# A hybrid mLSTM / Fourier / pooling backbone on eight cores: the first Fourier step's results stay in SBUF, and the modulation sums are reordered

## The chip, the cores and the metric

The kernel runs on the 8 cores of one Trainium2 chip. Every core does the same program on its own window of the token grid and nothing is exchanged between cores. The metric is the device time of one execution in microseconds, that of the slowest core; three executions of the kernel before gave a median of 1000.64 us. An execution of it was also profiled on every core, and the trace shown here is that of core 0, the slowest.

## The reference, cut to what matters

Two layers are computed. The change touches only the start of layer 0: the modulated norm of the input and the 2-D Fourier mixer.

```python
mod_x = jax.nn.silu(c) @ ada_w[l] + ada_b[l]             # c: (1, 1024), ada_w[l]: (1024, 3072)
shift_x, scale_x, gate_x = jnp.split(mod_x[:, None, :], 3, axis=-1)
hx = _rmsnorm(x, norm_g[l]) * (1 + scale_x) + shift_x    # x: (1, 1024 tokens, 1024 channels)
...                                                      # the same for 256 context tokens with c_ctx
def _fourier_mix(u, fw):                                 # u = hx @ win[:, 5*D:6*D], 4 groups of 256 channels
    ug = u.astype(f32).reshape(B, T, N_GROUPS_B, GROUP_B)
    y = jnp.fft.fft2(ug, axes=(1, 3), norm='ortho').real # over tokens and over a group's channels
    return jnp.einsum('btgc,gcd->btgd', y, fw.astype(f32)).reshape(B, T, D_B)
```

The rest of layer 0 (a bidirectional mLSTM of 4 heads, gates, an output projection) and all of layer 1 (pooling mixer) follow and are the same in both kernels.

## The kernel before

**Precision.** Every large product is made of three passes on TensorE (`three`, L841): a float32 operand is split into a rounded high part (a ScalarE copy) and a low part, the difference (a `tensor_tensor` subtract on GpSimd or VectorE), and high x high, high x low and low x high are summed.

**Start of layer 0.** The Fourier transform over 1024 tokens is taken before the input projection, since both are linear, and in two steps, 1024 = 64 x 16. The tokens come in eight tiles of 128 (`x_raw`), tile `i` holding the residues 2i and 2i+1 modulo 16. For each tile: sum of squares (ScalarE, `squares`), normalising (VectorE, `normalise`), high and low part, then the *first step* on TensorE (`("dft", i)`, six matmuls of 512 columns with the table `tab1`), which gives 96 rows: 2 residues x 24 window columns (23 used) x real and imaginary. VectorE copies them from PSUM to `st1[i % 3]` (`first_step`). The tile is also transposed into `hx` (`("tr", i)`, then `turned`). The eight tiles are followed by two context tiles, which are only normalised and transposed.

**The way from the first step to the second.** The second step needs, for four window columns at a time (`g`, six such groups, in the order `G_ORDER` = 1, 3, 4, 5, 0, 2), the rows of all 16 residues together. Before, ScalarE's DMA queue writes each `st1` to a scratch in DRAM as two DMAs of 48 rows x 4 KB (`spill`, L1312); SyncE's queue waits for all 16 (L625) and loads one tile `v_raw` per group (`load_spilled`, L602), three ahead and three later. Each `v_raw` is split (`v_split` on ScalarE, GpSimd or VectorE for the low part) and goes through the *second step* (`("st2", g)`, 24 matmuls of 128 columns with `tab2`). VectorE multiplies the result by the gain 1 + scale (`xh_t`, L1783), for two of the groups adds a shift term, and the result is split once more into `xh_hi` (ScalarE, L1358) and `xh_lo` (VectorE, L1764).

**The modulation.** The scale is the sum over eight blocks of `ada_w` (numbers 0 to 7) in plain float32 (`ada_block`, L862), the shift the sum over eight more (8 to 15), split in high and low parts (`ada_split`, L870). Each block is a load of 512 KB. There are 10 buffers `ada_buf`, so the last six loads stand behind the first three `v_raw` on SyncE's queue. On TensorE the scale's row is transposed after the first second-step group, shift blocks 8 and 9 come after the second, and blocks 10 to 15 ahead of the fourth; the shift's row (`("mods",)`) is transposed after the fourth.

**What follows.** `mix` (L924) makes the channel transform of a group from `ccs` and `fw`; then the projection `("wu", m)` of the transformed tokens starts, which waits for all six groups (`pe.wait_ge(xh_low, FG)`, L988). From there TensorE works through projections, scores and so on to the end.

**Order and queues.** The order is written by hand: each engine has one instruction list, and semaphores connect them. PSUM is handed out in rings (`Ring`, L145 is its wait): `RT` over three pairs of banks for the start, `RA` over all four. DMAs of SyncE run through one queue in the order of issue, those of ScalarE through another.

Of the kernel before, what the change touches and what calls it, by code (L numbers as in the profile page):

```python
# [162 lines left out]
def program(nc, vec_in, x_tok, ctx_tok, win_tok, ada_w, tiles, fourier_w, xw_in, scale_in, fg_in, ada_b1, tab_ident, tab1_in,  # L163
# [15 lines left out]
    with ExitStack() as stack:  # L179
# [68 lines left out]

        r = Region(KV, KV_END)
        x_raw = [r(f"x_raw{i}", [P, D]) for i in range(10)]  # L250
        tab1 = [r(f"tab1_{i}", [P, FB // 2, DFT_M], F32 if i == 0 else F32R) for i in range(3)]
        second = r.at
        x_hi, x_lo = [], []
        for i in range(2):
            x_hi.append(r(f"x_hi{i}", [P, D], F32R))
            x_lo.append(r(f"x_lo{i}", [P, D], F32R))
        st1 = [r(f"st1_{i}", [DFT_M, D]) for i in range(3)]
        hx = at("hx", [P, KB, TA], F32, HR + size([P, KB, TA]))
        r = Region(HR, HR + size([P, KB, TA]))
        mod_row = r("mod_row", [4, D])  # L260
        v_hi = [r(f"v_hi{i}", [P, D], F32R) for i in range(2)]
        v_lo = [r(f"v_lo{i}", [P, D], F32R) for i in range(2)]


        NB_ADA = 10
        IN_HR = NB_ADA - 2 * RING + 1
        ada_at = [r.at + i * size([P, D]) for i in range(IN_HR)] + [HR - (i + 2) * size([P, D]) for i in range(2 * RING - 1)]
        r.at += IN_HR * size([P, D])
# [4 lines left out]
        HIGH_FROM = 6  # L273
        ada_hi = [r(f"ada_hi{i}", [P, D], F32R) for i in range(2)]
        ada_hi += [at(f"ada_hi{2 + i}", [P, D], F32R, ada_at[HIGH_FROM + i]) for i in range(2)]
        ada_hi.append(at("ada_hi4", [P, D], F32R, HR - size([P, D])))
        NB_HI = len(ada_hi)
        sq_junk = at("sq_junk", [P, D], F32, HR - size([P, D]))

        r = Region(KV, KV + size([P, KB, 2, NW]) * 2)  # L280
        xh_hi = r("xh_hi", [P, KB, 2, NW], F32R)
        xh_lo = r("xh_lo", [P, KB, 2, NW], F32R)
        r = Region(second, KV_END)
        v_raw = [r(f"v_raw{i}", [P, D]) for i in range(3)]
        xh_t = [r(f"xh_t{i}", [P, 256, C4]) for i in range(2)]
        after_t = r.at
        fw = [r(f"fw{i}", [P, 2, DH]) for i in range(2)]
        ccs = r("ccs", [P, 2, 2, DH])
        yb_out = r("yb_out", [P, 2, NW])
        r = Region(second, after_t)  # L290
# [3 lines left out]
        cf_lo = r("cf_lo", [P, 2, 2, DH], F32R)  # L294
        h_t = at("h_t", [P, TA], F32, spare)

        r = Region(KV + 2 * (size([P, 2, TA]) + size([P, NCH, DH])), KV_END)
        g_i, g_f, g_e, g_b, g_g, g_s, g_n, g_m = [r(f"g_{n}", [64, TA]) for n in "ifebgsnm"]
# [97 lines left out]
        st1_dram = nc.dram_tensor("st1_scratch", [FG * C4 * 2 * FB, D], F32)  # L396
# [170 lines left out]
        def _(sp):  # L567
# [23 lines left out]
            def load_x(i):  # L591
                sp.dma_start(x_raw[i][:], x_tok[i] if i < NCX else ctx_tok[i - NCX]).then_inc(x_landed[i], 16)
# [680 lines left out]
        def _(act):  # L1273
# [52 lines left out]
            for i in range(NCX):  # L1326
# [9 lines left out]
                if i:  # L1336
                    spill(i - 1)
# [1066 lines left out]
```

## Time and profile before

| what | value |
|---|---|
| median of 3 runs (lowest, highest) | 1000.64 us (999.07, 1025.36) |
| the profiled execution | 997.99 us |
| span of its slowest core (core 0) | 996.4 us; the others 986.8 to 995.0 |
| mean granted TensorE clock, core 0 | 0.958 of full |
| busy: PE, PEld, DVE, ACT, POOL | 89%, 77%, 63%, 38%, 39% of the span |
| DMA | 126.69 MB, of it 117.86 on SyncE's queue |

PE is TensorE's matmuls, PEld its weight loads, DVE VectorE, ACT ScalarE, POOL GpSimd, SP SyncE; a name with q (ACTq, SPq) is the engine's instruction queue. The span runs from the first instruction to the last, and 1.6 us of the execution lie around it. A granted clock of 1.00 is 2.4 GHz and one of 0.50 is 1.2 GHz.

### The profile page before, as it was taken

The numbers are of one execution on the slowest core, as the hardware profiler recorded it, in microseconds if no ns is written. First come the engines' busy times: TensorE is split into PE (matmuls) and PEld (weight loads), VectorE is DVE, ScalarE is ACT, GpSimd is POOL, SyncE is SP. The second block draws the span as 40 slices with busy tenths as digits, with TensorE's granted clock in tenths as the row PEclk, the third lists the DMA queues.
The fourth block names the chain that finished last, engine by engine and source line by source line (L and its number), as shares of the span: only waits on it lengthen the run. The fifth ranks groups of instructions, "written<-read, shape, count | busy, mean of one in ns | idle before, by whom it ended". The sixth has DMA issues, their size and how long they took to land.

```text
span 996.4 us, 14096 instructions; the slowest of 8 cores (986.8 to 996.4 us)
## 1 busy us (share of the span) xinstructions
PE 885.4 (89%) x4970; PEld 771.2 (77%) x4970; DVE 623.2 (63%) x699; ACT 378.5 (38%) x487; POOL 392.2 (39%) x222
## 2 busy tenths in 40 slices
PE   3797999999999999999999979979879997875865
PEld 2457999988889899999967858748649996864754
DVE  4668454357732271611466877787886857899985
ACT  6673333232125222313551721713621333652552
POOL 2424222210030440306463282472552665953652
PEclk9996999999999999999999999999999997987888
DMA  9884122223102443156510421422405654853661
GB/s 280 285 273 125 54 70 72 85 100 106 43 24 86 109 76 76 44 172 198 177 53 22 149 85 44 149 82 77 154 22 175 213 177 169 275 165 112 222 220 63
DMA packets 45101, 126.69 MB, mean 127 GB/s; under 512 B 12408, under 2 KB 16376, under 8 KB 44648
## 3 DMA queue, kind: packets, MB, share of 16 engines
q1 hardware_dynamic: 35112, 117.86, 36.6%
q10 hardware_dynamic: 9920, 7.93, 3.4%
q8 instruction: 41, 0.67, 0.3%
q14 instruction: 28, 0.23, 0.1%
HBM read 115.81 MB, written 9.96 MB: 126 GB/s over the span
## 4 chain that ended last, share of the span: by engine, by line
PE 51%; DVE 23%; DVEq 7%; ACT 5%; issue 5%; DMA 4%; ACTq 1%; POOL 1%; SPq 1%; POOLq 0%
PE ps L843 15%; PE ps L844 14%; PE ps L845 14%; PE ps L1121 3%; DVE acc L1678 3%; DVE w_lo L495 2%; DVEq L2010 2%; PE ps L1128 2%; DVEq L2172 1%; DMA ada_buf<-in_ada_w 1%; DVE pool_b L2200 1%; DMA ada<-in_ada_w 1%; DVE p_buf L2009 1%; PE ps L932 1%; DVE dn L2029 1%
## 5 line engine op out<-in xcount | busy, mean ns | idle before, releaser
L495 POOL TENSOR_TENSOR w_lo<-w_raw,w_hi 128x1024 fp32r<-128x1024 f32 x107 | 274.4, 2573 | 408.3 <-ACT w_hi L1280 404.1
L1280 ACT ACTIVATE w_hi<-w_raw 128x1024 fp32r<-128x1024 f32 x129 | 134.9, 1055 | 97.8 <-PE ps L845 60.3
L843 PE MATMUL ps<-h_hi,w_hi 128*128 128x512 f32 (+4 forms) x344 | 116.0, 337 | 5.6 <-POOL h_lo L834 3.8
L844 PE MATMUL ps<-h_lo,w_hi 128*128 128x512 f32 (+4 forms) x344 | 115.7, 336 | 0.0
L845 PE MATMUL ps<-h_hi,w_lo 128*128 128x512 f32 (+4 forms) x344 | 115.4, 336 | 0.0
L1121 PE MATMUL ps<-p_buf,v_tok 128*128 128x368 f32 (+7 forms) x320 | 79.4, 395 | 28.7 <-DVEq L2085 28.5
L1121 PEld LDWEIGHTS ps<-p_buf,v_tok 128*128 128x128 f32 x320 | 54.9, 198 | 58.8 <-issue 44.3
L843 PE MATMUL ps<-w_hi,h_hi 128*128 128x256 f32 x320 | 91.5, 286 | 0.0
L844 PE MATMUL ps<-w_lo,h_hi 128*128 128x256 f32 x320 | 91.3, 285 | 0.0
L845 PE MATMUL ps<-w_hi,h_lo 128*128 128x256 f32 x320 | 91.2, 285 | 0.0
L843 PE MATMUL ps<-hw,w_hi 128*128 128x368 f32 (+1 forms) x256 | 88.6, 346 | 0.6 <-issue 0.2
L844 PE MATMUL ps<-hw,w_hi 128*128 128x368 f32 (+1 forms) x256 | 85.9, 335 | 0.0
L845 PE MATMUL ps<-hw,w_lo 128*128 128x368 f32 (+1 forms) x256 | 85.6, 334 | 0.0
L843 PEld LDWEIGHTS ps<-h_hi,w_hi 128*128 128x128 f32 x344 | 66.4, 193 | 12.9 <-issue 6.8
L825 POOL TENSOR_TENSOR p_sum<-p_sum,p_buf 128x368 f32<-128x368 f32 (+7 forms) x72 | 58.5, 833 | 32.1 <-DVEq L2085 31.9
L844 PEld LDWEIGHTS ps<-h_lo,w_hi 128*128 128x128 f32 x344 | 66.3, 193 | 6.1
L845 PEld LDWEIGHTS ps<-h_hi,w_lo 128*128 128x128 f32 x344 | 66.3, 193 | 5.7
L845 PEld LDWEIGHTS ps<-w_hi,h_lo 128*128 128x128 f32 x320 | 62.2, 194 | 0.0
L844 PEld LDWEIGHTS ps<-w_lo,h_hi 128*128 128x128 f32 x320 | 62.2, 194 | 0.0
L843 PEld LDWEIGHTS ps<-w_hi,h_hi 128*128 128x128 f32 x320 | 62.1, 194 | 0.1
L1678 DVE SCALAR_TENSOR_TENSOR acc<-ada,c_silu,acc 128x1024 f32<-128x1024 f32 x28 | 51.2, 1828 | 14.5 <-DMA ada<-in_ada_w 10.7
L1128 PE MATMUL ps<-q_t,k_t 128*128 128x368 f32 x160 | 58.3, 492 | 0.0
(306 smaller groups left out, 1941.5 us busy)
## 6 DMA issues: line engine op xcount, KB each, us to landing
w_raw<-in_tiles SPq DMA_DIRECT2D x129, 512.0 KB, 4.3
ada<-in_ada_w SPq DMA_DIRECT2D x32, 512.0 KB, 4.4
ada_buf<-in_ada_w SPq DMA_DIRECT2D x16, 512.0 KB, 21.4
x_raw<-in_x_tok SPq DMA_DIRECT2D x8, 512.0 KB, 12.8
hw<-hw_scratch SPq DMA_DIRECT2D x2, 1600.0 KB, 8.3
st_scratch<-st ACTq DMA_DIRECT2D x16, 192.0 KB, 6.7
v_raw<-st_scratch SPq DMA_DIRECT2D x5, 512.0 KB, 7.1
win_raw<-in_win_tok SPq DMA_DIRECT2D x4, 400.0 KB
```

Source lines behind the costliest of these rows:

```text
L495: return eng.tensor_tensor(w_lo[s][:], w_raw[s][:], w_hi[s][:].bitcast(F32), ALU.subtract).then_inc(w_low[BY_DVE[b]], 1)
L825: pool.tensor_tensor(p_sum[:, d, a:b], p_sum[:, d, a:b], part, ALU.add)
L843: pe.matmul(dst, ah, bh, start=start, stop=False)
L844: pe.matmul(dst, ah, bl, start=False, stop=False)
L845: return pe.matmul(dst, al, bh, start=False, stop=stop)
L932: ins = pe.matmul(pair[:, i, f * DH:(f + 1) * DH], ccs[:, f, k, i * P:(i + 1) * P], fw[g % 2][:, k, :], start=(k == 0), stop=(k == 1))
L1121: ins = pe.matmul(ps[2 + d][:, m, a:b], v_tok[h][:, j, m * P:(m + 1) * P], p_buf[n % PB][:, at_:at_ + b - a], start=(j == 0), stop=(j == N ...
L1128: ins = pe.matmul(dst[:, 0:NW], k_t[h][:, i, j * P:(j + 1) * P], q_t[:, i, :], start=(i == 0), stop=(i == 1))
L1280: act.activation(w_hi[SLOT[n]][:], w_raw[SLOT[n]][:], ACT.Copy).then_inc(w_high, 1)
L1678: ins = dve.scalar_tensor_tensor(acc[:], buf[:], col, acc[:], ALU.mult, ALU.add)
L2009: dve.scalar_tensor_tensor(dst, src, col, mk, ALU.subtract, ALU.max)
L2010: dve.drain().then_inc(e_set, 1)
```

## The change

1. *No DRAM scratch.* After each first-step tile, SyncE's queue (not ScalarE's) moves its 96 rows inside SBUF with six DMAs of 16 rows x 4 KB: rows 16g to 16g+15 of `st1` go to rows 16i to 16i+15 of the `v_raw` of group g. The 16 spills and the 6 loads fall away. The columns of `tab1` and the rows of `tab2` are put in the order that this needs. All six `v_raw` exist at once and all have 128 rows (the sixth had 96).
2. *Modulation.* 13 buffers for `ada_w`'s blocks (10 before), 5 high-part buffers that reuse the first blocks' places. On SyncE's queue four blocks are loaded ahead of the first move, then two after each tile's moves. The two context tiles are loaded after the third tile's moves, into the buffers of x tiles 0 and 1.
3. *Order on TensorE.* The scale's blocks come after x tiles 1 to 7 instead of from tile 4 on; then the scale's transposition and all eight shift blocks, and only then the six second-step groups, with the shift's transposition after the second.
4. *Loads behind.* The first four `wu` weight tiles are loaded once the shift is summed, `ccs` and the first two `fw` after the second group. `fourier_w` is laid out by the host so that a partition's piece is contiguous.

The core of the diff:

```diff
+            def move(i):
+
+                RT.read(sp, ("dft", i))
+                rows = 2 * C4 * 2
+                for at_g, g in enumerate(G_ORDER):
+                    sp.dma_start(v_raw[at_g][i * rows:(i + 1) * rows, :], st1[i % 3][g * rows:(g + 1) * rows, :]
+                                 ).then_inc(st1_moved[i % 3], 16)
...
-            for i in range(NCX, NCH):
-                load_x(i)
-            more = NB_ADA
-            for n in range(more):
+            for n in range(4):
                 load_ada(n)
-            for i in range(3):
-                sp.wait_ge(st1_spilled[i], 32 * len(range(i, NCX, 3)))
-            for at_g in range(3):
-                load_spilled(at_g)
-            for n in range(more, 2 * KB):
-                load_ada(n)
-            for at_g in range(3, FG):
-                load_spilled(at_g)
+            more = 4
+            for i in range(NCX):
+                move(i)
+                if i == 2:
+                    for n in range(NCX, NCH):
+                        load_x(n)
+                for n in range(more, min(more + 2, 2 * KB)):
+                    load_ada(n)
+                more = min(more + 2, 2 * KB)
...
+            RA.wait(sp, ("shift",))
+            for m in range(RING):
+                load(("wu", m))
+            RA.wait(sp, ("st2", G_ORDER[1]))
             sp.dma_start(ccs[:], ccs_in).then_inc(c_ccs, 16)
             load_fw(0)
             load_fw(1)
```

TensorE, with `ADA_AFTER = {1: (0,), 2: (1,), 3: (2,), 4: (3,), 5: (4, 5), 6: (6,), 7: (7,)}`:

```diff
-                if i == 4:
+                if i == 1:
                     pe.wait_ge(silu_c, 1)
-                if 4 <= i < NCX:
-                    ada_block(i - 4, ps[3])
-            for n in range(NCX - 4, KB):
-                ada_block(n, ps[3])
+                for n in ADA_AFTER.get(i, ()):
+                    ada_block(n, ps[3])
+            pair = RT.take(pe, ("scale",))
+            pe.wait_ge(row_read, 1)
+            turn_rows(pair[:, 0, :], 2).then_inc(RT.done, 1)
+            pair = RA.take(pe, ("shift",))
+            for n in range(KB, 2 * KB):
+                ada_split(n, pair)
```

ScalarE and VectorE around the second step:

```diff
             def v_split(at_g):
-                n = min(C4, WIN_W - C4 * G_ORDER[at_g]) * 2 * FB
-                act.wait_ge(vst_landed[at_g % 3], 16 * (at_g // 3 + 1))
+                if at_g == 0:
+                    for i in range(3):
+                        act.wait_ge(st1_moved[i], 16 * FG * len(range(i, NCX, 3)))
...
             v_split(0)
+            for n in range(KB + NB_HI, 2 * KB):
+                ada_high_of(n)
             v_split(1)
...
             for at_g in range(FG):
...
+                xh_high_of(at_g)
+                if at_g >= 2:
+                    highs_to(at_g - 2)
...
+            dve.wait_ge(v_high, 1)
+            dve.tensor_tensor(v_lo[0][:], v_raw[0][:], v_hi[0][:].bitcast(F32), ALU.subtract).then_inc(v_low_first, 1)
+            for n in range(KB + NB_HI, 2 * KB):
+                ada_low_of(n)
```

and `first_step(i)` waits, from i = 3 on, for the moves of tile i-3 (`st1_moved`) where it waited for its spills.

## Rows read from the trace of the kernel before

**Rows 1.** The page: busy time of the engines, and the chain's shares.
```profile
PE 885.4 (89%) x4970; PEld 771.2 (77%) x4970; DVE 623.2 (63%) x699; ACT 378.5 (38%) x487; POOL 392.2 (39%) x222
PE 51%; DVE 23%; DVEq 7%; ACT 5%; issue 5%; DMA 4%; ACTq 1%; POOL 1%; SPq 1%; POOLq 0%
```
**Rows 2.** Windows: stretch, length, busy of PE, PEld, DVE, ACT, POOL, clock, DMA share, GB/s.
```profile
0.00:10.00 10.00, 0.00 (x0) 0.00 (x0) 0.92 (x2) 3.56 (x6) 0.48 (x7) 1.00 0.75 213
10.00:45.00 35.00, 24.19 (x111) 14.53 (x112) 23.90 (x33) 28.14 (x45) 16.57 (x7) 1.00 0.97 321
45.00:55.00 10.00, 8.19 (x39) 4.14 (x40) 5.10 (x9) 4.81 (x8) 0.00 (x0) 1.00 0.57 156
55.00:80.00 25.00, 24.09 (x148) 15.04 (x146) 19.27 (x16) 14.67 (x15) 9.70 (x4) 1.00 0.98 305
84.10:95.40 11.30, 11.26 (x57) 11.28 (x57) 8.28 (x11) 4.81 (x5) 6.17 (x3) 0.50 0.09 30
100.40:173.00 72.60, 72.54 (x424) 71.74 (x425) 36.61 (x30) 22.90 (x24) 18.45 (x7) 1.00 0.19 63
```
**Rows 3.** Timeline of TensorE, 84 to 101 us: start, us, work, [idle before].
```profile
84.14 0.98 PE L884 MATMUL ps<-ident,mod_row 4*128 4x4 f32 x8 [4.25 <-ACT mod_row L1398]
95.35 4.67 PE L932 MATMUL ps<-fw,ccs 128*128 128x256 f32 x16
100.46 0.41 PE L843 MATMUL ps<-xh_hi,w_hi 128*128 128x368 f32 x1 [0.44 <-DVE xh_lo L1764]
```
**Rows 4.** Chain of waits, start to 130 us: start, us, what.
```profile
48.34 2.87 DMA st_scratch<-st
55.84 13.34 DMA ada_buf<-in_ada_w
```
**Rows 5.** DMA queues, 30 to 40 us, then 48.8 to 50.8 us: packets, MB, share of 16 engines.
```profile
q1 hardware_dynamic: 652, 2.38, 76.1%
q10 hardware_dynamic: 289, 0.91, 22.7%
...
q10 hardware_dynamic: 125, 0.39, 73.6%
```
**Rows 6.** Timeline of DVE: the last first-step copy, and the long `xh_lo`.
```profile
46.70 1.22 DVE L1693 COPY st<-ps 96x1024 f32<-96x1024 f32 x1 [1.35 <-PE ps L845]
74.53 5.74 DVE L1764 TENSOR_TENSOR xh_lo<-xh_t,xh_hi 128x1024 fp32r<-128x1024 f32 x1
```
**Rows 7.** Timelines of POOL and SyncE; the issues of modulation loads (ns min/median/max).
```profile
74.25 4.95 POOL L792 TENSOR_TENSOR v_lo<-v_raw,v_hi 96x1024 fp32r<-96x1024 f32 x2 [7.82 <-ACT v_hi L1349]
51.34 1.29 SPq L609 DMA_DIRECT2D v_raw<-st_scratch  x3
...
L599 SPq DMA_DIRECT2D ada_buf<-in_ada_w x16: 470/680/3492, 9.7 to 56.6; - x16
```
**Rows 8.** Timeline of ACT and PE in the first step's phase.
```profile
23.31 0.22 ACT L1334 ACTIVATE c_silu<-vec 128x16 f32<-128x16 f32 x1
21.55 0.45 PE L843 MATMUL ps<-x_hi,tab 128*96 128x512 f32 x1 [1.01 <-POOL x_lo L784]
33.17 1.88 PE L866 MATMUL ps<-ada_buf,c_silu 128*2 128x512 f32 x4
```
**Rows 9.** Groups of instructions, 55 to 101 us: count, busy us, mean ns, idle before.
```profile
L792 POOL TENSOR_TENSOR v_lo<-v_raw,v_hi 128x1024 fp32r<-128x1024 f32 (+1 forms) x5 | 12.9, 2588 | 30.6 <-ACT v_hi L1349 30.6
L1737 DVE TENSOR_TENSOR ada_lo<-ada_buf,ada_hi 128x1024 fp32r<-128x1024 f32 x8 | 10.1, 1308 | 0.6 <-issue 0.6
L1368 ACT ACTIVATE ada_hi<-ada_buf 128x1024 fp32r<-128x1024 f32 x7 | 7.1, 1047 | 0.7 <-DMA ada_buf<-in_ada_w 0.5
L877 PE MATMUL ps<-ada_lo,c_high 128*4 128x512 f32 x16 | 6.3, 396 | 0.0
L1349 ACT ACTIVATE v_hi<-v_raw 128x1024 fp32r<-128x1024 f32 (+1 forms) x6 | 6.2, 1056 | 3.6 <-DMA v_raw<-st_scratch 1.8 <-PE ps L845 1.8
```
**Rows 10.** Windows as in rows 2: one second-step group at the full clock.
```profile
59.80:62.70 2.90, 2.90 (x26) 2.79 (x25) 0.00 (x0) 1.02 (x1) 1.63 (x1) 1.00 0.98 288
```

More of the change, by code:

```diff
@@ L424, in program @@
         jobs_a += [("rows",)]
-        RA = Ring("pair", sem, [p[:] for p in ps], jobs_a)
+        RA = Ring("pair", sem, [ps[i][:] for i in (3, 0, 1, 2)], jobs_a)
         jobs_p = [("zb", m) for m in range(KB)]
@@ L613, in _ @@
             sp.dma_start(tab1[0][:], tab1_in).then_inc(c_tab1, 16)
-            load_x(1)
-            for i in range(2, NCX):
+            for i in range(1, NCX):
                 load_x(i)
@@ L640, in _ @@
             load_fw(1)
-            for m in range(RING):
-                if m < 1:
-                    sp.wait_ge(ada_used, NB_ADA)
-                else:
-                    RA.wait(sp, ("shift",))
-                load(("wu", m))
             sp.dma_start(mkb[:], mkb_in).then_inc(c_sel, 16)
@@ L951, in _ @@
                     pe.wait_ge(v_low_first, 1)
-                n = min(C4, WIN_W - C4 * g) * 2 * FB
                 for k in range(KB):
                     c = slice(k * P, (k + 1) * P)
-                    ins = three(pair[:, k // 4, (k % 4) * P:(k % 4 + 1) * P], v_hi[at_g % 2][0:n, c], v_lo[at_g % 2][0:n, c],
-                                tab2[1][0:n, :], tab2[2][0:n, :], True, True)
+                    ins = three(pair[:, k // 4, (k % 4) * P:(k % 4 + 1) * P], v_hi[at_g % 2][:, c], v_lo[at_g][:, c],
+                                tab2[1][:], tab2[2][:], True, True)
                 ins.then_inc(RA.done, 1)
                 if at_g == 1:
-                    pe.wait_ge(mod_read, 1)
-                    pair_s = RA.slot(("shift",))
-                    for n in range(KB, KB + 2):
-                        ada_split(n, pair_s)
-                if at_g == 3:
                     pair = RA.take(pe, ("mods",))
@@ L1057, in _ @@
             ins.then_inc(RA.done, 1)
-            RA.slot_read(pe, 0)
+            RA.slot_read(pe, 1)
             for i in range(2):
@@ L1310, in turned @@
                 ins.then_inc(RT.out(("tr", i)), 1)
-            def spill(i):
-                RT.read(act, ("dft", i))
-                rows = st1_dram[:].rearrange("(q b) n -> b q n", b=FB)
-                for b2 in range(2):
-                    act.dma_start(rows[2 * i + b2], st1[i % 3][b2 * 2 * DFT_W:(b2 + 1) * 2 * DFT_W, :]
-                                 ).then_inc(st1_spilled[i % 3], 16)
             act.wait_ge(consts_set, 2)
@@ L1743, in _ @@
             dve.drain().then_inc(ada_low, 1)
-            ada_low_of(KB)
-            ada_low_of(KB + 1)
-            dve.wait_ge(v_high, 1)
-            dve.tensor_tensor(v_lo[0][:], v_raw[0][:], v_hi[0][:].bitcast(F32), ALU.subtract).then_inc(v_low_first, 1)
-            dve.wait_ge(row_done, 1)
-            modulation(SCALE0, ps[3][:, 0, 0:2 * KB], 1)
-            modulation(SCALE0C, ps[3][:, 0, 0:2 * KB], 1, 1).then_inc(mod_read, 1)
+            for n in range(KB, KB + NB_HI):
+                ada_low_of(n)
+            pair = RT.wait(dve, ("scale",))
+            modulation(SCALE0, pair[:, 0, 0:2 * KB], 1)
+            modulation(SCALE0C, pair[:, 0, 0:2 * KB], 1, 1).then_inc(RT.out(("scale",)), 1)
             dve.drain()
```

186 lines of the change are left out of this document (77 added, 109 removed).

## The prediction

> **What bounds the kernel now.** I read the page first. TensorE is busy for 89% of the span and makes half of the chain that ended last; DMA is 4% of it [rows 1]. So a change of the start pays only by the time at which TensorE gets to its dense work. In the windows that moment is plain: from 100.4 us on it is busy without a gap (72.5 of 72.6 us), with the DMA engines at 19% [rows 2]. The timeline names the instruction: the first `wu` matmul at 100.46 us, released by the last `xh_lo` of VectorE [rows 3]. All that the change touches lies ahead of it and nothing behind it is altered, so the forecast is a forecast of this one time, which I call E. Every us of E is one us of the span.
>
> What sets E before? Three things in a row. First, the DMA engines are 97% busy from 10 to 45 us at 321 GB/s and 98% from 55 to 80 us at 305 GB/s, with a hole at 57% between, where the second step waits for the last spill [rows 2]. Second, the chain runs through that spill (SyncE freed at 51.34 us), then for 13.3 us through the load of a modulation block behind it, then through an `xh_lo` that took 5.7 us while GpSimd ran two `v_lo` at the same time [rows 4, 6, 7]. Third, TensorE waits 4.25 us for the shift's row and falls to half its clock (0.50 from 84.1 to 95.4 us), just where the last two second-step groups stand [rows 2, 3].
>
> **The change, part by part.** Call L the time when the last move has landed. ScalarE's `v_split(0)` waits for it, and everything of the second step follows. E is then L plus a tail.
>
> *L by bytes.* By 10 us the engines have moved 2.1 MB (213 GB/s) [rows 2]. Of the other loads ahead of L (8 x tiles, 2 context tiles and 16 modulation blocks of 0.52 MB, tables of 0.6 MB: 14.2 MB in all) 12.1 MB are left; at 321 GB/s they take 37.7 us, to 47.7 us. What falls away is 3.1 MB of spill and 2.9 MB of loads. What comes is 48 moves, 16 packets of 4 KB each: 48 packets per DMA engine, if they spread evenly.
>
> *A move's packet* has no row: nothing goes from SBUF to SBUF in this trace. Lower bound: the spill's packets in mixed traffic, 22.7% of 160 engine-us over 289 packets, 0.126 us [rows 5]. Nearest row: the last spill pair, which runs alone; 73.6% of 32 us over 125 packets, of which 96 are of 4 KB, so at most 0.245 us each [rows 5]. That it is dearer alone than mixed says that 48-row transfers do not use the engines fully. Upper bound: a move reaches 16 rows, a third of the spill's 48; if the rate is in proportion, 0.74 us. I take 0.245, the nearest row, and keep 0.126 and 0.74. 48 x 0.245 = 11.8 us, so the queue is empty at 59.5 us; half a microsecond lies between the last spill packet (50.8) and SyncE's next issue [rows 5, 7]: L = 60.
>
> The bound from the side of compute is earlier. TensorE now stands at the scale's first block after x tile 1, until `c_silu` (23.3 us), where it began tile 2 at 21.55; the block costs 1.88 us, so tile 2 starts at some 25.3, 3.7 us late [rows 8]. The blocks that stood behind the tiles now stand among them, 1.88 us a tile, while ScalarE, VectorE and GpSimd have slack; the last copy to `st1` moves from 46.7-47.9 to some 50 us [rows 6]. Six issues of about 0.43 us (three in 1.29) [rows 7] and a landing of 2.9 us [rows 4] make 55.5. That is hidden under L = 60 and is the least that L can be. SyncE's 48 issues cost 48 x 0.43 = 21 us of its queue, some 2.6 us a tile where TensorE needs over 4, so they are covered; were that cover gone they would end L at the queue rival below. The 16 issues that ScalarE loses (7 us in all at the same price) I cost at nothing: that engine is busy for 28 of 35 us there, and the tiles now go by TensorE's blocks [rows 2]. The new wait in `first_step(3)` and later (a move landed) stands behind the queue's backlog; with 3 buffers it holds VectorE's copies only while the queue is behind, which L by bytes has in it already.
>
> *The tail.* After L ScalarE makes `v_hi` (1.06 us) and the high parts of blocks 13 to 15 (3 x 1.05), VectorE the last low part (1.2), TensorE block 15 in four matmuls at 0.23 us spacing (0.9): the second step starts at L + 6.3 [rows 9]. This is new: the shift's last three blocks stand between the data and the second step. Then six groups. A group takes 2.9 us on TensorE at the full clock [rows 10] and 5.1 at half (two in 10.2 us, 85.1 to 95.35) [rows 2, 3]. GpSimd's `v_lo` (2.4) and VectorE's `xh_lo` (1.23) seem to exclude each other, as the 5.7 us row shows [rows 6, 7], so the loop is 3.6 us a group at the full clock. Transposing the shift's row adds 1.0 [rows 3]. From the last group to the first `wu` matmul stay the 5.1 us of before (95.35 to 100.46) [rows 3]. At full clock: 6.3 + 2.9 + 5 x 3.6 + 1.0 + 5.1 = 33.3. But TensorE has a gap of about 4 us while it waits for blocks 13 to 15, as long as the one (4.25 us) after which the clock fell for some 14 us before [rows 2, 3]; with it the first three groups cost 5.1: 6.3 + 15.3 + 1.0 + 3 x 3.6 + 5.1 = 38.5. I take 38.5 and keep both. The `wu`, `ccs` and `fw` loads are covered: 3 MB at 305 GB/s are 10 us and they have more than 20 [rows 2].
>
> *Sum.* E = 60 + 38.5 = 98.5 against 100.46: 2.0 us earlier. The profiled execution of 997.99 us would be 996.0; it lies 2.65 under the median of the runs, so I forecast 998.5 by the median. The gain in DMA volume is eaten by the order: before, part of the second step ran under the loads; now all of it stands after them. By itself this case spans L from 55.5 to 62 and tails of 33 to 38.5 (E 89 to 100.5), and with 3 us for what I left out, 989 to 1004.
>
> **The rivals.** *Narrow moves* (slower). Each move writes one band of 16 rows, and six in a row write the same band, in one queue with the loads. If 16 engines share what 16 rows can take, each packet costs between 0.4 and 0.74 us; at the middle, 0.57, the moves take 27 us, L = 47.7 + 27 + 0.5 = 75, E = 113.5, 13 us later: 1013.5; with 0.74, L = 83.7, 1022. It decides from 0.29 us a packet, where E equals 100.5. For it: the spill alone ran at 197 GB/s where the mixed traffic has 321 (0.39 MB in 2 us) [rows 2, 5]. Against: while it runs, loads of 128 rows stand in the same queues and may fill in, and the spill's own 0.245 is the nearest row.
>
> The Trainium skill, "SBUF — State Buffer", section "Door 1: The DMA port swizzle", states that 16 adjacent partitions reach only 4 of 16 ports and about 109 GB/s; an estimate from that page is 0.6 us for 64 KB, L = 77 and some 1015 us. The lower rate of the spill alone agrees in direction; no run here shows a move yet.
>
> *Cheap moves, early start* (faster). If a move's packet costs 0.126 and TensorE's clock holds, L is 55.5 and E = 89; if ScalarE, freed of its 16 issues (7 us), also pulls the first step ahead by half of them, E is near 85: 983 to 989. Against: the scale's blocks now stand among the tiles.
>
> *The queue as the bound* (clearly slower). 48 small DMAs, 12 blocks and 2 tiles share SyncE's queue with waits for each `st1` copy in order. Were each held for 1 us when the queue is full (the issue of a block took 0.68 at the median and 3.5 at most [rows 7]), 62 us of issue, from some 18 us on (tile 0 is through a little before tile 2 starts), would put L over 80: 1020 or more.
>
> **How the numbers follow.** Forecast 0.48, narrow moves 0.38, early start 0.07, queue 0.07. The range takes the forecast's span and narrow moves up to a packet of 0.66 us: 989 to 1018. 2% is 20 us, about what a measurement of this kernel tells from no change; a gain of 20 us needs E at 80, under what even the early start gives, so faster has 0.03; slower has the queue's cases and the end of narrow moves, 0.10; within 2% 0.87.
>
> **What would show it.** The first `wu` matmul is at E. If my steps hold: the moves end at about 60 us; `v_hi` of the first group starts there; the second step 6 us later, at half clock for three groups; the DMA share is above 0.9 from 10 to 58 us. Narrow moves show as a DMA share near 1 at well under 250 GB/s between 30 and 70 us, a mean packet of SyncE's queue above 0.3 us in that stretch, and first-step copies waiting for `st1` moves. The queue rival shows as issues of the moves over 0.8 us with idle DMA engines. What would make me wrong beside these: a wait between TensorE and ScalarE over the modulation blocks (a high-part buffer freed late), or a clock that stays low into the `wu` projections.

## The result, and the profile after

The changed kernel takes 1033.84 us at the median of four runs (1027.33 to 1039.08) against 1013.0 us (999.07 to 1033.34) for the kernel before in runs made beside it; the ratio of the comparable runs is 1.032, 95% interval 1.018 to 1.046. The forecast was 998.5 with a range of 989 to 1018: the kernel is slower, though the interval does not settle whether by more than 2%, and the time lies above the range. The profiled execution of after takes 1027.33 us; its slowest core is core 3 with a span of 1025.8 us (the eight cores: 1015.1 to 1025.8), 29.4 us more than core 0 of before. Lines of the page:

```profile
span 1025.8 us, 14113 instructions; the slowest of 8 cores (1015.1 to 1025.8 us)
PE 898.1 (88%) x4970; PEld 778.7 (76%) x4970; DVE 626.0 (61%) x699; ACT 379.3 (37%) x487; POOL 389.9 (38%) x222
PE 54%; DVE 20%; DMA 7%; DVEq 7%; ACT 5%; issue 4%; SPq 1%; POOL 1%; ACTq 0%; POOLq 0%
v_raw<-st SPq DMA_DIRECT2D x48, 64.0 KB, 16.3
```

Against [rows 1], DMA has gone from 4% to 7% of the chain. Where it stands in the chain is told by the chain's own pieces (start, length, what), those before 90 us:

```profile
25.31 14.54 DMA v_raw<-st
44.25 23.75 DMA v_raw<-st
72.41 11.51 DMA v_raw<-st
```

Fifty of the first 84 us are moves. The windows (from:to, length, then busy us of PE, PEld, DVE, ACT and POOL with counts, granted clock, DMA share, GB/s), to be laid beside [rows 2]:

```profile
10.00:45.00 35.00, 26.78 (x103) 14.35 (x104) 21.21 (x26) 24.60 (x37) 14.70 (x6) 0.95 1.02 236
45.00:55.00 10.00, 7.39 (x26) 2.77 (x25) 3.95 (x5) 4.05 (x9) 2.35 (x1) 0.98 1.01 238
55.00:80.00 25.00, 15.17 (x59) 7.08 (x58) 12.60 (x19) 8.86 (x10) 0.00 (x0) 0.67 1.01 182
100.00:110.00 10.00, 10.00 (x49) 10.00 (x49) 7.33 (x4) 4.22 (x5) 4.03 (x2) 0.50 0.53 188
110.00:120.00 10.00, 9.22 (x44) 9.06 (x44) 9.16 (x9) 2.68 (x3) 7.97 (x3) 0.50 0.00 0
128.50:201.00 72.50, 72.49 (x415) 71.66 (x416) 36.12 (x30) 22.49 (x23) 16.01 (x6) 0.98 0.20 62
```

The engines of the DMA are as full as before (a packet counts whole in the stretch where it starts, so a share can pass 1), but between 10 and 45 us they carry 236 GB/s where they carried 321, and from 55 to 80 us 182 where they carried 305. The dense part begins only at 128.5 us, and it runs as it did (72.49 of 72.5 us). The timelines of the instructions that mark the stages (start, length, engine, line, operation; in brackets the idle time before it and what ended it):

```profile
68.10 1.22 DVE L1658 COPY st<-ps 96x1024 f32<-96x1024 f32 x1 [5.50 <-DMA v_raw<-st]
84.06 1.06 ACT L1341 ACTIVATE v_hi<-v_raw 128x1024 fp32r<-128x1024 f32 x1 [11.13 <-DMA v_raw<-st]
87.72 0.59 PE L867 MATMUL ps<-ada_hi,c_both 128*4 128x512 f32 x1 [6.85 <-DVE ada_lo L1702]
128.51 0.41 PE L834 MATMUL ps<-xh_hi,w_hi 128*128 128x368 f32 x1 [3.05 <-DVE xh_lo L1731]
```

The last is the first `wu` matmul, E: 128.51 us against 100.46 [rows 3]. That is 28.05 of the 29.4 us of span. Over the eight cores, span minus E is 893.0 us on average before and 894.3 after: nothing that counts happened behind E.

So E is what the experiments are compared by, with the start of the first `v_hi` (L in the prediction); both are medians over the eight cores, read from the one trace of each kernel. In some executions one die ran at a lower granted clock, which lengthens the whole run behind E whatever the kernel. The last column is the median over the cores of each core's own difference.

| kernel | first `v_hi` | second step starts | E | E minus first `v_hi` |
|---|---|---|---|---|
| before | 55.4 | 59.5 | 99.7 | 44.2 |
| after | 81.4 | 89.7 | 125.7 | 44.4 |
| src_wide | 78.9 | 86.8 | 120.5 | 41.5 |
| dst_wide | 71.1 | 79.3 | 114.9 | 43.2 |
| both_wide | 71.6 | 80.0 | 114.7 | 43.9 |
| hbm_narrow | 79.5 | 87.4 | 122.8 | 44.0 |
| hbm_wide | 69.9 | 78.4 | 113.8 | 41.5 |
| half_moves | 62.1 | 70.6 | 105.6 | 43.2 |
| act_moves | 78.4 | 93.1 | 133.2 | 55.1 |
| after_late | 79.8 | 82.4 | 122.4 | 42.5 |
| after_warm | 79.9 | 88.3 | 122.4 | 41.7 |
| after_pool | 79.2 | 87.0 | 120.0 | 41.3 |
| dram_order | 63.5 | 76.9 | 113.7 | 51.2 |
| dram_late | 63.8 | 69.6 | 107.2 | 42.6 |
| dram_scale | 70.8 | 75.5 | 113.2 | 42.0 |
| dram_best | 71.5 | 76.3 | 109.9 | 38.3 |
| before_reorder | 55.0 | 59.1 | 99.2 | 44.0 |
| before_warm | 55.8 | 59.7 | 99.4 to 100.3 on four cores, 106 to 108.5 on four | 45.1 to 45.2, and 49.5 to 51.7 |

Cores of one run differ by some 6 us in the first `v_hi` and in E (after: 78.3 to 84.1, and 122.3 to 128.5), so a difference of 2 us between two kernels says little. On the median core the whole loss, 26 us, lies ahead of the first `v_hi`. The medians of the full times, for completeness: src_wide 1057.13, dst_wide 1051.07, both_wide 1050.45 and dram_order 1049.73 beside 1035.59 for before on their chip; hbm_narrow 1050.77, act_moves 1060.3 and after_late 1049.89 beside a single 1022.98; hbm_wide 1032.21 beside 1013.9; none has an interval. After_warm has one comparable execution, 1020.22 beside 998.99.

### The profile page after: what moved, and what is told of

It reads as the page before. It is cut to its first block, busy times and chain, and to the rows that moved or that the text cites. A ratio compares the mean times of both kernels' runs of the same rounds, so it can differ in the third digit from the quotient of the medians.

```text
span 1025.8 us, 14113 instructions; the slowest of 8 cores (1015.1 to 1025.8 us)
## 1 busy us (share of the span) xinstructions
PE 898.1 (88%) x4970; PEld 778.7 (76%) x4970; DVE 626.0 (61%) x699; ACT 379.3 (37%) x487; POOL 389.9 (38%) x222
## 4 chain that ended last, share of the span: by engine, by line
PE 54%; DVE 20%; DMA 7%; DVEq 7%; ACT 5%; issue 4%; SPq 1%; POOL 1%; ACTq 0%; POOLq 0%
PE ps L834 15%; PE ps L835 15%; PE ps L836 15%; DMA v_raw<-st 5%; PE ps L1102 3%; DVE acc L1642 2%; DVEq L1973 2%; PE ps L1109 2%; DVE w_lo L495 2%; DVEq L2135 1%; DMA ada<-in_ada_w 1%; ACT w_hi L1261 1%; SPq L609 1%; DVE pool_b L2163 1%; DVE p_buf L1972 1%
## 5 line engine op out<-in xcount | busy, mean ns | idle before, releaser
L495 POOL TENSOR_TENSOR w_lo<-w_raw,w_hi 128x1024 fp32r<-128x1024 f32 x107 | 271.2, 2541 | 414.9 <-ACT w_hi L1261 410.8
L836 PEld LDWEIGHTS ps<-w_hi,h_lo 128*128 128x128 f32 x320 | 62.1, 194 | 0.0
## 6 DMA issues: line engine op xcount, KB each, us to landing
x_raw<-in_x_tok SPq DMA_DIRECT2D x8, 512.0 KB, 11.5
```

The source lines that it names most:

```text
L495: return eng.tensor_tensor(w_lo[s][:], w_raw[s][:], w_hi[s][:].bitcast(F32), ALU.subtract).then_inc(w_low[BY_DVE[b]], 1)
L836: return pe.matmul(dst, al, bh, start=False, stop=stop)
```

## The experiments

### Which side of a move is dear, and what the order costs without moves

Three kernels keep all 48 moves and their bytes and change only which rows they touch; the columns of `tab1` and the rows of `tab2` are permuted to fit. A fourth keeps the new order and buffers but goes through a scratch in DRAM again (one DMA of 96 rows a tile on ScalarE's queue, six loads of 128 rows).

```diff
-  sp.dma_start(v_raw[at_g][i * rows:(i + 1) * rows, :], st1[i % 3][g * rows:(g + 1) * rows, :]
+  sp.dma_start(v_raw[at_g][i * rows:(i + 1) * rows, :], st1[i % 3][g:FG * rows:FG, :]      # src_wide
+  sp.dma_start(v_raw[at_g][i:P:NCX, :], st1[i % 3][g * rows:(g + 1) * rows, :]             # dst_wide
+  sp.dma_start(v_raw[at_g][i:P:NCX, :], st1[i % 3][g:FG * rows:FG, :]                      # both_wide
...
+  act.dma_start(st1_dram[:].rearrange("(q b) n -> b q n", b=NCX)[i], st1[i % 3][:])        # dram_order, per tile
+  sp.dma_start(v_raw[at_g][:], st1_dram[g * P:(g + 1) * P, :])                             # dram_order, per group
```

src_wide:

> Only the source is spread (every sixth row of st1); the destination stays a band of 16 rows. Mirror of the run before: near 84 us for the first v_hi if the written band sets the rate, near 60 to 65 if the read side does.

dst_wide:

> Only the destination is spread (every eighth row of v_raw); the source stays 16 neighbouring rows of st1. If the written band is what is narrow (six moves in a row write the same 16 rows): first v_hi near 60 to 65 us. If the read side is: near 84. If both sides count alike: between, as the narrower side still sets the rate, so also near 84.

both_wide:

> The changed kernel with each move's 16 rows spread: it reads every sixth row of st1 and writes every eighth row of v_raw (both tables reordered to match), same 48 moves, same bytes, same queue. Theory W (a move is slow because its 16 rows are neighbours on either side): a 4 KB packet falls to about 0.25 us, the last move lands near 60 us instead of 84.1, the first wu matmul comes at 100 to 106 instead of 128.5, and the whole is level with the kernel before to 0.8% slower (1000 to 1008 against 1000). Theory P (moves inside SBUF are slow whatever rows they touch, or the cost is per DMA): nothing changes, 3% slower than before, first v_hi at 84.

dram_order:

> The changed kernel's buffers and order (13 buffers, shift summed ahead, context tiles late), but the scratch in DRAM is kept: one 96-row spill per tile on ScalarE's queue, six v_raw loads behind all of them, two in flight at a time. Theory W or P (the moves carry the loss): the last spill lands at about 52 us, the first v_raw at 57 to 60 us, the first wu matmul at 98 to 104, time level with the kernel before within 0.5%. Theory O (the new order carries the loss, for example the shift between data and second step and the low clock): still 2% or more slower, first wu matmul at 115 or later.

Measured: spreading the rows that are written takes 10 us off the first `v_hi` (81.4 to 71.1, where 60 to 65 was expected), spreading the rows that are read takes 2.5, and both together are no better than the written side alone (71.6). With the DRAM scratch in the same order it is 63.5. The spans of cores 4 to 7 are 1002.7 to 1014.5 us (dst_wide), 1005.1 to 1012.4 (both_wide), 1008.7 to 1017.3 (dram_order) and 1011.6 to 1019.9 (src_wide), where cores 4 to 7 of the profiled executions of after and before, on another chip, have 1015.1 to 1023.6 and 988.4 to 994.7.

By the price of a move's packet I mean the engine time that the queue takes more for each of the moves' 768 packets, with what the loads beside them lose; it is not how long one packet lasts. It comes from the queues' shares from 0 to 88 us. A row gives the queue's packets, megabytes and its share of the 16 engines' time. First of after, core 3 (a whole line, as those below), then dram_order, core 6, then dst_wide, core 6, then src_wide, core 6:

```profile
q1 hardware_dynamic: 5856, 17.38, 89.7%
```

```profile
q1 hardware_dynamic: 5924, 20.01, 73.9%
q10 hardware_dynamic: 896, 3.15, 8.8%
```

```profile
q1 hardware_dynamic: 6130, 18.40, 82.2%
```

```profile
q1 hardware_dynamic: 5856, 17.38, 84.5%
```

In dram_order SyncE's queue has only loads: 73.9% of 16 x 88 us over 20.01 MB is 52 engine-us a MB, 0.21 us for 4 KB. In after 3.15 of the 17.38 MB are the moves' 768 packets; the other 14.23 MB at 52 are 740 engine-us, 89.7% are 1263, and (1263 - 740) / 768 = 0.68 us a packet on this core. The row of dst_wide gives 0.47 in the same way, (1157 - 793) / 768; its cores lie from 0.33 to 0.50. The row of src_wide gives 0.59. Over the eight cores the medians are 0.62 in after, 0.59 in src_wide, 0.40 in dst_wide and 0.40 in both_wide; the 96-row spills of dram_order cost 8.8% of 1408 over 768, 0.16 us. The moves' price rests on that of the loads beside them; with the 58 us a MB that these show in act_moves (below) it is 0.49 rather than 0.60 on core 6, whose share is 85.5%.

That the loads bear a part can be read from the packets' own durations. Of the 3702 packets of 4 KB that start on SyncE's queue from 10 to 84 us in after (core 3), 1572 take over 0.3 us, twice as many as the moves have, and only 126 over 0.6; in dram_order (core 3) it is 491 of 4047 over 0.3.

What follows: a move is limited by the narrow band that it writes. Of the 26 us at the first `v_hi`, 18 are the moves as against the scratch in the same order (81.4 - 63.5), ten of these the band; and 8 us are there without any move (63.5 - 55.4), of the new order and its queue. At E, which decides the time, the 26 us divide otherwise: 12 are the moves (125.7 - 113.7) and 14 the order, or 15 and 7 with 3 for the place of the shift's last blocks, if one goes by way of after_late and dram_late (125.7, 122.4, 107.2, 99.7). So the order without any move costs 7 to 14 us of E.

### Whether the source matters, and how many bytes

hbm_narrow and hbm_wide take the same 64 KB from the input `x` in DRAM instead of `st1`, to the narrow band and to every eighth row, so the Fourier branch of both works on other numbers; half_moves moves 2 KB of each row and leaves the other half of `v_raw` at zero (GpSimd clears it at the start).

```diff
-  sp.dma_start(v_raw[at_g][i * rows:(i + 1) * rows, :], st1[i % 3][g * rows:(g + 1) * rows, :]
+  sp.dma_start(v_raw[at_g][i * rows:(i + 1) * rows, :], x_tok[i, g * rows:(g + 1) * rows, :]   # hbm_narrow
+  sp.dma_start(v_raw[at_g][i:P:NCX, :], x_tok[i, g * rows:(g + 1) * rows, :]                   # hbm_wide
+  sp.dma_start(v_raw[at_g][i * rows:(i + 1) * rows, 0:512], st1[i % 3][g * rows:(g + 1) * rows, 0:512]  # half_moves
```

hbm_narrow:

> The changed kernel with every move replaced by a load of the same 16 rows x 4 KB from x in DRAM into the same band of v_raw (the Fourier branch then works on other numbers; that part of the result is left out). Engine time per 4 KB packet so far: 0.60 us for the moves, 0.16 for the DRAM spills, 0.21 for 128-row loads. If the narrow written band sets the price (theory W): 0.5 to 0.6 us again and the first v_hi still at 78 to 84 us. If the path from SBUF to SBUF does (theory P): about 0.2 us, first v_hi near 60 to 65.

hbm_wide:

> As hbm_narrow (the 48 moves read x from DRAM, so that part of the result is left out), but written to every eighth row of v_raw. If reading from 16 rows of SBUF adds to a move's price: well under the 0.47 us of dst_wide, 0.2 to 0.3 us a packet, first v_hi at 60 to 65. If the written side alone sets it: 0.4 to 0.5 us and 70 to 72 as dst_wide.

half_moves:

> The changed kernel, but each move carries only the first 2 KB of its 16 rows (the second halves of v_raw are zeroed, so half of the Fourier branch's input is left out). Same 48 DMAs and packets. If a move's price is bytes into a narrow band (theory W): 0.30 us a packet instead of 0.60, 14 us less engine time, first v_hi near 67 us. If it is a price per packet or per DMA (theory P'): still 0.5 to 0.6 us, first v_hi near 78 to 81.

Measured: from DRAM into the same band 79.5 us, 0.57 us a packet; from DRAM to every eighth row 69.9, 0.39 us. The rows of hbm_narrow (core 4), hbm_wide (core 6) and half_moves (core 3), which give 0.57, 0.39 and 0.25:

```profile
q1 hardware_dynamic: 5856, 17.38, 83.6%
```

```profile
q1 hardware_dynamic: 6536, 19.89, 83.3%
```

```profile
q1 hardware_dynamic: 7296, 19.37, 79.2%
```

Neither is different from the moves inside SBUF by more than 2 us: the source is of no matter, the band written is. With half the bytes the first `v_hi` starts at 62.1 and E is 105.6. A packet of 2 KB has a price of 0.24 us at the median of the cores, which is by chance the price that the forecast took for one of 4 KB; and the forecast's L was 60. Here the moves' 768 packets can be told by their size: each lasts 0.12 to 0.14 us on average, by core, so about half of the price is not in their own time. VectorE's wait for moves shrinks with the price. After (core 3; on core 2 it is 17.9 us) and half_moves (core 2), the waits of VectorE from 10 to 85 and 10 to 65 us (line, releaser: us in total, times, longest):

```profile
DVE st L1658 <- DMA v_raw<-st: 23.1, 5, 6.7
```

```profile
DVE st L1660 <- DMA v_raw<-st: 5.6, 3, 3.1
```

One execution of half_moves takes 1005.05 us against 998.99 of before beside it (no interval): even with half the bytes the moves do not pay for the new order.

### The moves on a queue of their own

```diff
-            for i in range(NCX):
-                move(i)                  # SyncE
+                if i:
+                    move(i - 1)          # ScalarE, behind its work of tile i
+            move(NCX - 1)
```

> The 48 moves of the changed kernel are issued on ScalarE's queue, where the spills had been, so that on each DMA engine they alternate with the loads instead of standing in line with them. If moves are dear because all 16 engines stand in moves of one band at the same moment (theory W): loads fill in, a move's packet falls to 0.2 to 0.35 us and the first v_hi comes at 62 to 70 us. If a move's packet costs 0.6 us by itself: first v_hi at 78 or later; then ScalarE's 48 issues of 0.57 us (27 us) may also push the first step.

Queues of act_moves, core 1, 0 to 88 us, and ScalarE's timeline there:

```profile
q1 hardware_dynamic: 4320, 14.23, 58.4%
q10 hardware_dynamic: 1536, 3.15, 16.8%
```

```profile
60.52 9.42 ACTq L1289 DMA_DIRECT2D v_raw<-st  x12
79.13 1.04 ACT L1343 ACTIVATE v_hi<-v_raw 128x1024 fp32r<-128x1024 f32 x1
93.90 1.01 ACT L1360 ACTIVATE mod_row<-ps 4x1024 f32<-4x1024 f32 x1 [6.36 <-PE ps L859]
```

A packet now takes 0.31 us by its own queue's share, and its price, with what the loads lost (58 instead of 52 us a MB), is 0.42; the median of the cores is 0.43, less than 0.62. The gain does not reach the second step, since 12 of the moves stand in one piece in ScalarE's list at 60.5 us, 9.4 us long, ahead of its own work; the high parts that TensorE needs come after it and E is 133.2, the worst of all. The cheaper packet is shown, the cause of it (two queues served in turn) only supposed.

### The tail: clock, order and GpSimd

After_late runs shift blocks 13 to 15 after the second group; after_warm puts 28 filler matmuls into TensorE's wait of 6.85 us ahead of block 13; after_pool makes the low and high parts of the `wu` tiles 1 to 3 after the loop of groups; before_warm puts 36 fillers into before, in the 4.25 us ahead of the shift's row.

```diff
-  for n in range(KB, 2 * KB): ada_split(n, pair)                    # after_late: 13 to 15 in the loop, after at_g == 1
+                if n == KB + NB_HI:                                 # after_warm
+                    for _ in range(28): pe.matmul(ps[1][0:DFT_M, 0, :], tab1[1][:, 0, :], ...)
-                if at_g >= 2:                                       # after_pool
-                    highs_to(at_g - 2)
+                if at_g == 2:
+                    highs_to(0)
...
+                    for _ in range(36): pe.matmul(pair[:, 1, 0:P], tab2[1][:], tab2[2][:], ...)   # before_warm
```

after_late:

> The changed kernel, but the last three shift blocks (13 to 15) are summed after the second second-step group, and the shift's row is turned after the third, so that the second step starts as soon as its data is there. Moves unchanged, first v_hi near 81. Theory O (the shift ahead of the second step lengthens the tail): second step starts 3 us after the first v_hi instead of 8.5, tail from first v_hi to the first wu matmul 36 to 40 us instead of 44.3. Rival (the tail is bound by the loop of v_lo, second step and xh_lo and the clock, whatever starts it): 43 to 45 us.

after_warm:

> The changed kernel with 28 idle-filling matmuls (96 x 512, results not used) on TensorE between shift blocks 12 and 13, the place where it otherwise waits 6.9 us. Moves unchanged, first v_hi near 81. Theory C (the half clock over four of the six second-step groups comes from this gap): the groups run at 2.9 us, and the tail from first v_hi to the first wu matmul falls from 44.3 to 36 to 40 us. Rival (the clock falls for something else, or VectorE and GpSimd bind the tail anyway): 43 us or more.

after_pool:

> The changed kernel, but the high parts of wu tiles 1 to 3 are made after the last second-step group instead of among them, so that GpSimd has only one weight tile's low part to make there. Theory G (GpSimd's low parts block VectorE's two-input work, which then binds the tail): the two tiny sd operations fall from 3.6 us to under 1 and the tail from 44.3 to 38 to 41. Rival (TensorE at half clock binds): tail 43 to 45, the freed time is waited elsewhere.

before_warm:

> The kernel before, with 36 idle-filling matmuls (128 columns, not used) in the 4.25 us in which TensorE waits for the shift's row. Theory C: the last two second-step groups and the first channel transform run at the full clock, first wu matmul at 94 to 97 instead of 99.8, time 0.3 to 0.5% less. Rival: VectorE's chain after the groups binds, first wu matmul at 99 to 100, no change.

*after_late*: the second step starts 2.5 us after `v_hi` instead of 8.4, and yet E minus `v_hi` is 42.5 rather than 44.4. Four of the 6 us are given back in the groups.

*after_warm*: windows of core 3.

```profile
78.00:90.00 12.00, 12.00 (x62) 7.66 (x60) 4.63 (x4) 5.87 (x6) 3.05 (x1) 1.00 0.09 19
90.00:100.00 10.00, 9.44 (x74) 9.31 (x73) 6.69 (x4) 5.67 (x5) 4.75 (x2) 0.83 0.99 268
100.00:110.00 10.00, 9.22 (x44) 9.06 (x44) 8.63 (x9) 5.13 (x5) 7.16 (x3) 0.50 0.26 87
```

The fillers kept the clock at 1.00 through the stretch, where in after it was 0.50 from 85.4 to 92.2 us with blocks 13 to 15 in it. On six of the eight cores, this one among them, it fell to 0.50 all the same at or in the third group and stayed there to the last, as in after. On cores 1 and 5 it held until the last group. So the wait ahead of block 13 is not enough to explain the half clock of the last groups; whether it has a part in it stays open. What the clock is worth can be read from the same two cores. Core 1:

```profile
90.00:100.00 10.00, 9.45 (x88) 9.32 (x87) 6.23 (x4) 5.96 (x6) 5.01 (x3) 1.00 0.82 245
100.00:110.00 10.00, 5.35 (x42) 5.13 (x40) 8.94 (x10) 5.01 (x5) 8.06 (x4) 0.93 0.43 113
```

With the clock held TensorE is busy for 5.35 of 10 us and VectorE for 8.94, and the tail is 41.7 us there and 40.1 on core 5, against 41.3 to 45.7 on the other six. So even at the full clock the tail stays above the forecast's 38.5: TensorE's clock is not what binds it there. At the median it is 41.7 us, 2.7 less than in after, which is within what cores differ by.

*before_warm*: 1004.4 us against 998.99, ratio 1.0056 (95% 1.0007 to 1.0105): a little slower. On core 0 the matmuls ahead of the fillers were at half clock already (0.41 us each), and the fillers took 7.88 us where those of core 1, at the full clock, took 4.18:

```profile
84.28 7.88 PE L967 MATMUL ps<-tab,tab 128*128 128x128 f32 x36
```

On four cores so (E 106 to 108.5), on the other four E is 99.4 to 100.3, as in before. Work put in against a falling clock gained nothing on either kind of core.

*after_pool* is the one edit of the tail that took something away in plain rows. After, core 3, and after_pool, core 2: VectorE's two tiny operations on the shift (128 x 8), GpSimd beside them, and VectorE's adding of the shift in the last group.

```profile
115.35 3.56 DVE L1744 TENSOR_SCALAR sd<-mod,vec 128x8 f32<-128x8 f32 x2
113.24 5.65 POOL L495 TENSOR_TENSOR w_lo<-w_raw,w_hi 128x1024 fp32r<-128x1024 f32 x2
123.32 2.10 DVE L1754 TENSOR_TENSOR xh_t<-xh_t,sd 128x8 f32<-128x8 f32 x1
```

```profile
110.29 1.39 DVE L1744 TENSOR_SCALAR sd<-mod,vec 128x8 f32<-128x8 f32 x2
108.19 3.33 POOL L495 TENSOR_TENSOR w_lo<-w_raw,w_hi 128x1024 fp32r<-128x1024 f32 x1
117.30 0.17 DVE L1754 TENSOR_TENSOR xh_t<-xh_t,sd 128x8 f32<-128x8 f32 x1
```

The pair of them ends with GpSimd's pass in both (118.9 beside 118.9; 111.7 beside 111.5) and is shorter where one `w_lo` stands there rather than two. The adding of the shift stands beside the third `w_lo` in after (GpSimd from 123.04 to 125.39 us) and takes 2.10 us, 0.17 where that `w_lo` is gone; both differences are there on all eight cores. From the last `v_hi` to E the time is 18.8 us on nearly all cores of after and 15.9 in after_pool. So 3 us of the tail were the `w_lo` put beside the last two groups. One execution took 1018.91 us; before beside it 998.99.

### Can the new order win with the scratch?

Dram_late is dram_order with the shift's last blocks as in after_late; dram_scale adds the scale's blocks back at tile 4 and later; dram_best adds the edit of after_pool. Before_reorder takes before and puts the copy of the shift's row and the last `v_hi` ahead of the third `xh_hi` on ScalarE.

```diff
-        ADA_AFTER = {1: (0,), 2: (1,), 3: (2,), 4: (3,), 5: (4, 5), 6: (6,), 7: (7,)}
+        ADA_AFTER = {4: (0,), 5: (1,), 6: (2,), 7: (3,), 9: (4, 5, 6, 7)}     # dram_scale, dram_best
```

dram_late:

> The order-alone kernel with DRAM scratch (first v_hi at 63.6, first wu matmul at 113.9 in the median of the cores), with the last three shift blocks again behind the second group. Theory O: the second step starts at 66 to 67 instead of 76.7 and the first wu matmul comes at 103 to 107. Rival: below 3 us of gain, as the half clock and the loads of v_raw bind.

dram_scale:

> dram_late with the scale's blocks back where they were before (from tile 4 on, four behind the context tiles). Theory B (blocks among the first tiles slow the first step): last st1 copy at 48 to 50 instead of 54, first v_hi at 57 to 60 instead of 63.8, first wu matmul at 101 to 104 instead of 107. Rival (the DMA queue, with 12 blocks and the late context tiles, sets the pace): first v_hi at 62 or later.

dram_best:

> dram_scale and the fewer weight splits of after_pool together. If the parts add: first wu matmul 3 us earlier than dram_scale, 98 to 101, level with the kernel before. If not: no earlier than dram_scale.

before_reorder:

> The kernel before with one change of ScalarE's order: the copy of the shift's row and the high part of the last v_raw come ahead of the third xh_hi, which waits for VectorE. Theory S (TensorE's 4.25 us wait at 80 us is ScalarE standing in that xh_hi): the wait goes, first wu matmul at 95 to 97 instead of 99.8, time 0.3 to 0.4% less. Rival (VectorE, blocked by GpSimd, sets the end of this stage): 99 to 100, no change.

*dram_late*: E 107.2, 6.5 us better than dram_order, since there the second step waited 13 us behind the shift's blocks. *dram_scale*: the last copy to `st1` starts at 49.23 (core 5), where dram_late has 50.9 to 53.5 on its cores, as expected, but the first `v_hi` moved the other way, from 63.8 to 70.8. ScalarE's timeline of dram_scale, core 5:

```profile
65.09 1.01 ACT L1339 ACTIVATE mod_row<-ps 2x1024 f32<-2x1024 f32 x1 [4.09 <-PE ps L856]
67.12 2.94 ACT L1333 ACTIVATE ada_hi<-ada_buf 128x1024 fp32r<-128x1024 f32 x3
69.96 1.04 ACT L1350 ACTIVATE v_hi<-v_raw 128x1024 fp32r<-128x1024 f32 x1
```

`v_hi` itself waited for nothing. The load of the first `v_raw` was issued at 58.0 us, and the six take 4.7 us to land at the median, so the data was there by about 63; but the scale's row, for which ScalarE waits 4.09 us on TensorE now that its last blocks come after the context tiles, and the shift's high parts are ahead of it in the list. The block order and the list are tied to each other, and my edit moved one of them only. *dram_best* keeps that loss and has the shortest tail, 38.3. *before_reorder* takes the gap of 4.25 us off TensorE: on core 6 it has no wait over 1.6 us between 78 and 97 us. Still its matmuls from 81 to 91 us ran at half clock (0.41 us each). The window from there on:

```profile
84.00:97.10 13.10, 13.03 (x49) 11.50 (x48) 11.47 (x14) 4.99 (x5) 4.70 (x2) 0.54 0.01 2
```

TensorE is busy for 13.03 and VectorE for 11.5 of the 13.1 us, and E moves by 0.6 us (99.2). Taking the wait away gained next to nothing; the time is 1014.17 us beside 1013.9. The full times of the others are 1034.37 (dram_late), 1029.35 and 1024.3 us (dram_scale, dram_best) beside 1022.98 and 1013.9 of before, none with an interval. No version beat the kernel before.

## Why the prediction was wrong, point by point

**That one time, E, decides**: right. E moved by 28.05 us, the span by 29.4.

**Loads of 14.2 MB at the old rate**: right. 740 engine-us over 16 engines are 46.3, with the 2 us before the first packet 48.3, against 47.7.

**A move's packet, 0.245 us: this is the step that failed.** It measured 0.68 us on the slowest core and 0.62 at the median. 48 packets per engine are 32.7 us and not 11.8: 20.9 us more. That is what the queue lost for each of them, not how long they lasted, and it is the size that the sum needed. I had called the spill pair of 48 rows the nearest row [rows 5] and the proportion by rows an upper bound. The proportion (0.74 for a third of the rows) came nearer, and I passed it over since loads of 128 rows stand in the same queue. In part it came near by luck: the spill's 48 rows were read, not written, and the rows read made no difference here (0.59 against 0.62). The loads do not fill in: with moves in the queue all 16 engines are held (share 1.02) and the mixed rate falls to 236 GB/s. The Trainium skill, "SBUF — State Buffer", section "Door 1: The DMA port swizzle", gave the estimate of 0.6 us for a move, and the 0.62 here agrees with it. For every eighth row its port table gives 8 ports, twice as many, and so an estimate of 0.3; the traces show 0.40.

**The queue is empty at once after the last move**: a small miss. With 0.6 us more of the loads' term the sum is L = 60 + 20.9 + 0.6 = 81.5 against the measured 84.06. The 2.6 us that are left are put down to the engines' not ending together: in after the share falls from 1.05 at 76 to 78 us to 0.08 at 82 to 83.

**The bound from compute, 55.5 us**: not reached in any kernel. The copies wait for moves (23.1 us in all), the last starts at 68.10 and not at 50. In half_moves it starts at 51.5, and 62.1 is the earliest start of `v_hi` with moves. I took the wait of `first_step(3)` as one that the queue's backlog has in it already, and that held: the engines stay full while the copies wait (shares 1.01 and 1.02), so the copies that start 18 us late add nothing of their own to L.

**An issue of 0.43 us**: it is 0.57 (48 issues, 507 to 668 ns), 27.4 us in all rather than 21. Covered, as said: SyncE's queue was waiting for copies.

**The tail, 38.5 us**: 44.45 on core 3, 5.9 more. 2.2 of it is the start of the second step (8.5 us after `v_hi` and not 6.3): all of blocks 13 to 15 ran after it, twelve matmuls at half clock, and not only the last. VectorE's list has `v_lo` ahead of the first of them. 3.0 more is GpSimd's `w_lo` on VectorE's tiny operations (after_pool); I had costed GpSimd and VectorE excluding each other in the loop, but not the `w_lo` that the change leaves beside groups 3 to 5. The remaining 0.7 is not placed. By the timeline of core 3, 2.2 of the 5.9 lie ahead of the groups, 1.0 in them and 2.7 behind the last one (7.8 us from 120.67 to E, for which I had 5.1). The half clock came, first over blocks 13 to 15 and then in the last four groups, not in the first three (the clock was 1.00 from 95 to 98 us). The wait alone does not explain it: it came too where the wait was filled (six cores of after_warm) or gone (before_reorder). And where it did not come, on two cores of after_warm, the tail was 41.7 and 40.1 us: the 5.2 us that the sum gave to the clock are not what this tail has in it.

**The rivals.** *Narrow moves* (0.38) is what happened, in mechanism (of the rows written; the rows read do not count) and in sign. At the measured 0.62 its own sum gives L = 78 and E = 116.5, 1016.5; the missing 12 us to core 3 of after are its dearer packet (0.68: 3), the uneven end and the loads (3) and the tail (6). *Queue as bound*: against it, issues of 0.57 us while the DMA engines are full. *Early start*: no sign of it. Of my signs for narrow moves, a share near 1 at under 250 GB/s and copies that wait for moves came true; the mean packet of SyncE's queue above 0.3 us did not (0.26 on core 3), as a quarter of the packets there are under 512 B. **The range** ended at 1018 since it took the narrow case only to 0.66 us and with the forecast's tail unchanged; a tail at its upper error in the same case was left out.

**What was removed, in the same unit.** The spill's 768 packets at 0.18 us (10.0% of 1408 engine-us at most) and 3.0 MB of loads at 52 (five tiles of 128 rows and one of 96; the prediction has 2.9) are 138 + 157 engine-us, 18 us on each of the 16 engines. The moves take 30 at the median price (48 x 0.62). I had weighed 6.0 MB against 3.1 MB.

## What to carry to other kernels

A transfer into SBUF is priced by how few rows it writes as much as by its bytes: a 4 KB packet into 16 neighbouring rows cost its queue 0.62 us of engine time where one of a 96-row spill took 0.16, and the loads queued with it paid a part. Before a round trip through DRAM is replaced, count engine time (packets by price, from a row with as narrow a destination), not megabytes, and where there is no such row, take the dear case as the likely one, not as a bound. And an order of blocks on TensorE has to be moved together with the lists of the engines that feed it, or the gain turns into a wait in another list.

## What the runs showed that I had not expected

- The rows read do not matter: every sixth row or 16 adjacent ones, SBUF or DRAM, cost the same (0.57 to 0.62 us) when the band written is narrow.
- Written over every eighth row a packet still costs 0.40 us, twice the 0.21 of a load of 128 rows. Whether that is the rest of the band's price or that of small DMAs was not separated.
- The same packet has a price of 0.43 us on a second queue (0.32 by its own share), against 0.62 in the queue of the loads.
- TensorE's granted clock falls to 0.50 in the groups of small matmuls even when a filler has kept it at 1.00 ahead of them (on six cores of eight), and with no wait ahead of them (before_reorder); in after_late (core 3) it was 0.50 from 85 to 98 us and 0.98 from 98 to 110. What brings it down here stays open.
- Two VectorE operations on 128 x 8 elements take 3.56 us beside two GpSimd subtractions and 1.39 beside the end of one; a third takes 2.10 us beside one and 0.17 without it.
- The half clock costs this tail little: with the clock held until the last group it was 40.1 and 41.7 us, since VectorE, and not TensorE, was the busy engine there.
